# The FFN's down projection with tokens stationary over all 1024 features, and a final norm by token

### What does this kernel compute?

```python
x = x + CrossAttn(...)                                   # (tokens, 1024)
a, bgate = jnp.split(rmsnorm(x, g_ffn) @ w_ffn_in, 2, axis=-1)
x = x + (jax.nn.silu(a) * bgate) @ w_ffn_out             # (tokens, 2816) @ (2816, 1024)
y = rmsnorm(x, g_final)                                  # x / sqrt(mean(x*x) + 1e-6) * g_final
```

### Which lines change?

All 1024 features are done with tokens stationary, one unit a row block (so the weights are no longer repacked on the host). The two float32 feature blocks go. Eight units, not seven, have early buffers, the eighth in the place of `rb`; twelve units, not eleven, are prepared between the FFN's rows, and only the last two write the rest elsewhere. The final norm of the prompt is done token by token; the sample's sum is turned by eight products with a column of ones. The upper half of the prompt's output is stored first, then the lower half together with the sample. The diff without declarations and host code:

```diff
-EXTRA = 7
+EXTRA = 8
 THIGH = 13
-LATE = 12
+LATE = FB - 2
 EARLY = 3
...
             sp.dma_start(t["mem_v"], vnat[:, :, :]).then_inc(stored, 16)
             sp.dma_start(grow[:, :], t["g_rows"]).then_inc(small_in, 16)
             load_upto(UNITS - 1)
+            sp.wait_ge(y_half_made, 1)
+            sp.dma_start(t["y"][:, KB + W:YW], y_all[:, KB + W:YW]).then_inc(stored, 16)
             sp.wait_ge(y_made, 2)
-            sp.dma_start(t["y"][:, W:YW], y_all[:, W:YW]).then_inc(stored, 16)
+            sp.dma_start(t["y"][:, 0:KB + W], y_all[:, 0:KB + W]).then_inc(stored, 16)
             sp.wait_ge(stored, 8 * 16)
 
         @block.gpsimd
...
                     act.wait_ge(stored, 6 * 16)
                 if j >= THIGH:
                     act.wait_ge(used, DOWN + j - THIGH + 1)
-                width = D if j < TU - 1 else W
-                act.activation(flat_unit(down_high(j))[:, 0:width], flat_unit(down_raw(j))[:, 0:width], ACT.Copy).then_inc(hi_made, 1)
+                act.activation(down_high(j)[:, :, :], down_raw(j)[:, :, :], ACT.Copy).then_inc(hi_made, 1)
 
             def row_hi(f):
                 act.wait_ge(s_made, f + 1)
...
                     down_hi(DOWN_AT.index(f))
             row_hi(FB - 1)
             act.preload_act_table_set(LN_EXP)
-            for j in range(len(DOWN_AT), TU):
+            for j in range(len(DOWN_AT), FB):
                 down_hi(j)
-                if j == len(DOWN_AT) + 2:
-                    for n, (a, b) in enumerate(((0, W), (W, TM))):
+                if j == len(DOWN_AT) + 3:
+                    for n in range(2):
                         act.wait_ge(turned, n + 1)
-                        act.activation(x3t[:, a:b], bank[n][:, 0:b - a], ACT.Copy).then_inc(turned_made, 1)
-
-            for n, (a, b) in enumerate(((W, TM), (0, W))):
+                        act.activation(x4t[:, n * W:(n + 1) * W], bank[n][:, :], ACT.Copy).then_inc(turned_made, 1)
+
+            for n in range(2):
+                cols = slice(n * W, (n + 1) * W)
                 act.wait_ge(x4t_made, n + 1)
-                act.activation(x3t[:, a:b], x4t[:, a:b], ACT.Square, accum_out=row_ss[:, n:n + 1]).then_inc(row_ss_made, 1)
-            for d in range(TB, KB):
-                act.wait_ge(x4_made, 1 if d == TB else 3)
-                act.activation((ysum if d == TB else ysq)[:, :], xres[:, d, :], ACT.Square).then_inc(x4_sq, 1)
+                act.activation(dump[:, cols], x4t[:, cols], ACT.Square, accum_out=row_ss[:, n:n + 1]).then_inc(row_ss_made, 1)
+            act.wait_ge(row_ss_made, ROW_SUMS + 2)
+            act.wait_ge(bias_made, 1)
+            step(act.activation(row_root[:, :], row_ss[:, 1:2], ACT.Ln, scale=1.0 / D, bias=row_bias[:, 0:1]))
+            act.activation(row_root[:, :], row_root[:, :], ACT.Exp, scale=-0.5).then_inc(row_root_made, 1)
+            act.wait_ge(row_root_made, 1)
+            act.wait_ge(x4t_made, 3)
+            act.activation(y_all[:, KB + W:YW], y_all[:, KB + W:YW], ACT.Copy, scale=row_root[:, 0:1]).then_inc(y_half_made, 1)
             act.wait_ge(ss4_done, 1)
-            step(act.activation(rb4[:, :], bank[4][:, 0:NC], ACT.Ln, scale=1.0 / D, bias=eps[:, 0:1]))
-            act.activation(rb4[:, :], rb4[:, :], ACT.Exp, scale=-0.5).then_inc(rb4_made, 1)
-            act.wait_ge(ss4_done, 2)
-            step(act.activation(row_root[:, :], bank[5][:, 0:1], ACT.Ln, scale=1.0 / D, bias=row_bias[:, 0:1]))
-            act.activation(row_root[:, :], row_root[:, :], ACT.Exp, scale=-0.5).then_inc(rb4_made, 1)
-            act.wait_ge(rb4_made, 2)
-            act.wait_ge(x4t_made, 3)
-            step(act.activation(y_all[:, 0:W], x4t[:, 0:W], ACT.Copy, scale=row_root[:, 0:1]))
-            act.dma_start(t["y"][:, 0:W], y_all[:, 0:W]).then_inc(stored, 16)
+            step(act.activation(sroot[:, :], bank[4][:, 0:1], ACT.Ln, scale=1.0 / D, bias=eps[:, 0:1]))
+            act.activation(sroot[:, :], sroot[:, :], ACT.Exp, scale=-0.5).then_inc(row_root_made, 1)
 
         @block.vector
         def _(dve):
...
             def sample_part(j):
 
                 dve.wait_ge(*use_of(DOWN + j))
-                for k, half, at, width in UNIT_PIECES[j]:
-                    dve.wait_ge(s_made, k + 1)
-                    w = flat_unit(down_raw(j))[:, at:at + width]
-                    out = sacc[:, half * W:half * W + width]
-                    if k == 0:
-                        dve.tensor_scalar(out, w, s[:, k, OWN:NC], None, ALU.mult).then_inc(part_added, 1)
+                dve.wait_ge(s_made, j + 1)
+                if j:
+                    dve.wait_ge(part_added, added[0])
+                for half in range(2):
+                    cols = slice(half * W, (half + 1) * W)
+                    w, out = flat_unit(down_raw(j))[:, cols], sacc[:, cols]
+                    if j == 0:
+                        dve.tensor_scalar(out, w, s[:, j, OWN:NC], None, ALU.mult).then_inc(part_added, 1)
                     else:
-                        dve.wait_ge(part_added, added[0])
-                        dve.scalar_tensor_tensor(out, w, s[:, k, OWN:NC], out, ALU.mult, ALU.add).then_inc(part_added, 1)
-                    added[0] += 1
+                        dve.scalar_tensor_tensor(out, w, s[:, j, OWN:NC], out, ALU.mult, ALU.add).then_inc(part_added, 1)
+                added[0] += 2
 
             def down_part(j):
 
...
                 else:
                     dve.wait_ge(used, DOWN + j - LATE + 1)
                 dve.wait_ge(hi_made, len(SPLIT) + j + 1)
-                width = D if j < TU - 1 else W
-                dve.tensor_tensor(flat_unit(down_low(j))[:, 0:width], flat_unit(down_raw(j))[:, 0:width],
-                                  flat_unit(down_high(j))[:, 0:width].bitcast(F32), ALU.subtract).then_inc(lo_made, 1)
+                dve.tensor_tensor(down_low(j)[:, :, :], down_raw(j)[:, :, :], down_high(j)[:, :, :].bitcast(F32),
+                                  ALU.subtract).then_inc(lo_made, 1)
 
             dve.wait_ge(rbx_made, 2)
             for f in range(FB):
...
             row(FB - 1)
             row_lo(FB - 2)
             row_lo(FB - 1)
-            for j in range(len(DOWN_AT), TU):
+            for j in range(len(DOWN_AT), FB):
                 down_part(j)
 
-            for j in range(LATE, LATE + 3):
+            for j in range(LATE, FB):
                 sample_part(j)
             dve.wait_ge(turned_made, 2)
-            for m, (n, a, b) in enumerate(((1, W, TM), (0, 0, W))):
-                dve.wait_ge(down_done, m + 1)
-                dve.tensor_tensor(x4t[:, a:b], bank[6 + n][:, 0:b - a], x3t[:, a:b], ALU.add).then_inc(x4t_made, 1)
-            sample_part(TU - 2)
-            sample_part(TU - 1)
-            dve.wait_ge(down_done, 3)
-            dve.tensor_tensor(xres[:, TB, :], bank[2][:, 0:NC], xres[:, TB, :], ALU.add).then_inc(x4_made, 1)
-            dve.wait_ge(row_ss_made, ROW_SUMS + 2)
-            step(dve.tensor_tensor(row_sum[:, :], row_ss[:, 0:1], row_ss[:, 1:2], ALU.add))
-            dve.tensor_scalar(row_bias[:, :], row_sum[:, :], 1.0 / D, EPS, ALU.mult, ALU.add).then_inc(x4_sum, 1)
-
-            dve.wait_ge(turned, 3)
-            step(dve.tensor_reduce(sdown[:, :], pm[:, 0:2, :].rearrange("p b (k m) -> p (b k) m", k=4)[:, 0:TB, :], AX_X, ALU.add))
-            dve.tensor_tensor(xres[:, 0:TB, OWN:NC], xres[:, 0:TB, OWN:NC], sdown[:, :].unsqueeze(2), ALU.add).then_inc(x4_made, 1)
-            dve.wait_ge(x4_made, 2)
-            step(dve.tensor_tensor(ssqr[:, :].unsqueeze(2), xres[:, 0:TB, OWN:NC], xres[:, 0:TB, OWN:NC], ALU.mult))
-            step(dve.tensor_reduce(ssqr[:, 0:1], ssqr[:, :], AX_X, ALU.add))
-            dve.wait_ge(x4_sq, 1)
-            dve.tensor_tensor(ysum[:, OWN:NC], ysum[:, OWN:NC], ssqr[:, 0:1], ALU.add).then_inc(x4_sum, 1)
+            for n in range(2):
+                cols = slice(n * W, (n + 1) * W)
+                dve.wait_ge(down_done, n + 1)
+                dve.tensor_tensor(x4t[:, cols], bank[6 + n][:, :], x4t[:, cols], ALU.add).then_inc(x4t_made, 1)
             dve.wait_ge(small_in, 32)
             dve.wait_ge(x4t_made, 2)
-            dve.tensor_tensor(x4t[:, :], x4t[:, :], grow[:, :], ALU.mult).then_inc(x4t_made, 1)
-            dve.wait_ge(down_done, 4)
-            dve.tensor_tensor(xres[:, KB - 1, :], bank[3][:, 0:NC], xres[:, KB - 1, :], ALU.add).then_inc(x4_made, 1)
-            dve.wait_ge(rb4_made, 1)
-            dve.wait_ge(x4g_made, 3)
-            dve.tensor_tensor(y_all[:, TM:TM + 2 * NC].rearrange("p (k c) -> p k c", k=2), xg[:, TB:KB, :],
-                              rb4[:, :].unsqueeze(1).to_broadcast([P, 2, NC]), ALU.mult)
-            dve.tensor_scalar(y_all[:, TM + 2 * NC:YW].unsqueeze(2), xg[:, 0:TB, OWN:NC], rb4[:, OWN:NC], None, ALU.mult).then_inc(y_made, 1)
-            dve.wait_ge(rb4_made, 2)
-            dve.wait_ge(x4t_made, 3)
```

(96 more changed lines are left out.)

### What does the profiler show before the change?

The page is one execution under the profiler, slowest core; times in us unless marked ns, Lnnn a source line. Parts: engine busy times, 40 slices in busy tenths (PEclk is TensorE's granted clock), DMA queues, the critical chain, the costliest instruction groups (busy, mean ns, idle before and its releaser), DMA issues.

```text
span 361.5 us, 6067 instructions; the slowest of 8 cores (358.6 to 361.5 us)
## 1 busy us (share of the span) xinstructions
PE 352.2 (97%) x2536; PEld 331.9 (92%) x2536; DVE 191.7 (53%) x310; ACT 125.4 (35%) x214; POOL 32.0 (9%) x49
## 2 busy tenths in 40 slices
PE   5999999999999999999999999999999999999994
PEld 5999899888889999999999888999999999998894
DVE  1771189975003479722346664142368752699543
ACT  2756785074102297110024062003223321338012
POOL 1010031070000008100300000030000000000000
PEclk9899999999999999999999999999999999999999
DMA  6999983600005699855999998999999999990801
GB/s 148 303 334 323 318 277 101 199 0 2 0 0 208 187 299 194 221 195 206 299 328 341 295 324 269 339 294 293 341 323 335 295 306 297 297 296 2 286 5 59
DMA packets 24390, 82.59 MB, mean 228 GB/s; under 512 B 4249, under 2 KB 4761, under 8 KB 23339
## 3 DMA queue, kind: packets, MB, share of 16 engines
q1 hardware_dynamic: 23067, 78.14, 68.7%
q10 hardware_dynamic: 1296, 4.06, 3.8%
HBM read 78.98 MB, written 3.21 MB: 227 GB/s over the span
## 4 chain that ended last, share of the span: by engine, by line
PE 90%; DMA 5%; ACT 2%; DVE 1%; SPq 1%; issue 0%; ACTq 0%
PE pm L1142 38%; PE pm L1153 11%; PE pm L1245 4%; PE pm L1243 4%; PE pm L1244 4%; DMA raw<-in_weights 3%; PE pm L1463 2%; PE pm L1464 2%; PE pm L1465 2%; PE pm L1382 2%; PE pm L1497 2%; PE pm L1383 2%; PE pm L1384 2%; PE pm L1164 2%; PE pm L1302 2%; PE pm L1304 2%
## 5 line engine op out<-in xcount | busy, mean ns | idle before, releaser
L1142 PE MATMUL pm<-xg,raw 128*128 128x129 f32 x832 | 93.6, 274 | 0.0
L1142 PEld LDWEIGHTS pm<-xg,raw 128*128 128x128 f32 x832 | 93.2, 191 | 0.0
L490 ACT ACTIVATE w_hi<-raw 128x1024 fp32r<-128x1024 f32 x22 | 22.7, 1054 | 49.0 <-DMA raw<-in_weights 35.2
L746 DVE TENSOR_TENSOR w_lo<-raw,w_hi 128x1024 fp32r<-128x1024 f32 x20 | 25.3, 1278 | 8.1 <-ACT w_hi L490 7.9
L1074 DVE TENSOR_TENSOR ab<-pm,rb 128x258 f32<-128x258 f32 x22 | 9.3, 425 | 30.0 <-PE pm L1142 24.8
L699 ACT ACTIVATE ab<-ab 128x129 f32<-128x129 f32 x22 | 6.8, 312 | 50.3 <-DVE ab L1074 50.3
L1142 PE MATMUL pm<-xog,raw 128*128 128x129 f32 (+1 forms) x192 | 23.2, 278 | 0.0
L1142 PEld LDWEIGHTS pm<-xog,raw 128*128 128x128 f32 x192 | 22.7, 191 | 0.0
L1243 PE MATMUL pm<-w_hi,xp_hi 128*128 128x512 f32 x56 | 21.9, 391 | 0.0
L1245 PE MATMUL pm<-w_lo,xp_hi 128*128 128x512 f32 x56 | 21.8, 389 | 0.0
L1244 PE MATMUL pm<-w_hi,xp_lo 128*128 128x512 f32 x56 | 21.8, 389 | 0.0
(11 more groups left out here) (297 smaller groups left out, 685.8 us busy)
## 6 DMA issues: line engine op xcount, KB each, us to landing
raw<-in_weights SPq DMA_DIRECT2D x117, 512.0 KB, 7.8
extra<-in_weights ACTq DMA_DIRECT2D x7, 512.0 KB, 8.6
xp<-in_x_before SPq DMA_DIRECT2D x7, 448.0 KB, 10.1
xt<-in_x_rows SPq DMA_DIRECT2D x3, 1024.0 KB, 20.5
xt<-in_x_rows SPq DMA_DIRECT2D x2, 512.0 KB, 21.2
mem<-in_mem SPq DMA_DIRECT2D x1, 1024.0 KB, 6.5
kc<-in_cache_k SPq DMA_DIRECT2D x1, 1024.0 KB, 8.1
vc<-in_cache_v SPq DMA_DIRECT2D x1, 1024.0 KB, 9.4
```

The source lines that it names most:

```text
L490: act.activation(w_hi[high(m)][:, :, :], raw[n % NSLOT][:, :, :], ACT.Copy).then_inc(hi_made, 1)
L746: dve.tensor_tensor((w_hi[4 + n % 2] if n < 4 else w_lo[n % NSLOT])[:, :, :], raw[n % NSLOT][:, :, :], w_hi[high(m)][:, :, :].bitcast(F32) ...
L1142: last = pe.matmul(out, raw[u % NSLOT][:, k, :], x[:, k, cols], start=k == 0, stop=k == KB - 1)
```

### How long did it take before?

| what | before |
|---|---|
| time, median of 3 runs | 362.56 us |
| the profiled execution | 363.23 us, span 361.5 us |
| TensorE (PE) busy | 352.2 us, 97% |
| VectorE (DVE) busy | 191.7 us, 53% |
| ScalarE (ACT) busy | 125.4 us, 35% |
| DMA | 82.59 MB, mean 228 GB/s |
| granted TensorE clock, slowest core | 0.994 |

### What was expected?

TensorE was taken to bound the stage: ending 3.1 us earlier, with a tail about 1 us longer, it would save 1 to 2.3 us, likeliest 1.7 us, giving 360.8 us (358.8 to 363.6 us in 8 of 10 cases).

### Did it help?

The kernel now needs 0.51% less time.

| what | before | after |
|---|---|---|
| time, median of 10 runs each | 363.17 us | 361.0 us |
| ratio of the times | | 0.9949, 95% interval 0.9925 to 0.9973 |
| span of the profiled execution, slowest core | 361.5 us | 358.8 us |
| first product of the projection to the first sum behind it | 34.39 us | 31.70 us |
| from there to the issue of the last store | 3.38 us | 3.80 us |

The kernel became 0.5% faster: small, but clear of its uncertainty. The ratio is of the runs in which both halves of the cores kept their clock (7 before, 8 after); the other five took 382 to 419 us.

The account below looks back on a forecast made before the run.

Parts of the forecast that it names:

- 88 passes for two feature blocks: TensorE in the down projection: the change removes these passes, 7.5 + 2.6 us, which count in full.
- Where TensorE ends: End of the projection: 132 products take 30.4 us, eight transposes about 0.9 us; TensorE ends near 352.2 us, 3.1 us earlier.
- a late unit: VectorE behind the FFN: each of eight units needs 2.55 us, with a split of 1.15 us and two sample products of 0.70 us.
- unit 19: Late in the projection: VectorE has this unit split 1.7 us ahead of TensorE, just enough.
- the sample sum: VectorE's last sample products: done at 351.4 us, so the sum is there when TensorE ends.
- The way to the other side: VectorE's late units: at 3.0 us each TensorE waits at late splits, some 4 us more, ending at 364.5 us.
- The tail: After the projection: adding, scaling and the sample's chain grow by about 1 us; last store issued near 356.3 to 357.6 us.

### Why was the prediction right?

- **What bounds the stage.** The prediction said that TensorE works through the down projection without idle time and that its 88 passes for two feature blocks count in full. That holds: at the full clock the stage from the first product to the first sum went from 34.39 to 31.70 us, 2.7 us less on every core, and TensorE has no wait in it. This exchange of 88 float32 passes of 129 columns for 66 products that are 256 columns longer is the main cause of the gain; the new tail is not, as it grew. With TensorE's old work put back alone, the stage became 1.1 us and 0.9 us longer on two chips that granted less clock. There the time went from 392.74 to 393.98 us (1.24 of the 1.54 us gained) and, on the other chip, from 395.85 to 396.41 us, within the scatter of the runs. By the distance between its row blocks at the full clock, 1.497 against 1.40 us, it is worth 2.5 us, an estimate. No run of it at the full clock exists, and on the second chip 2 us of the difference from the kernel before stay unexplained.
- **Where TensorE ends.** The forecast was 352.2 us, from 132 products at 0.23 us and eight transposes; it ended at 352.3 us. It began 0.18 us earlier than put, though, and the row was 31.70 us long instead of 31.4 us: the products are 0.233 us apart, which makes 30.7 us of 132 and not 30.4 us. So the stage fell by 2.7 us instead of the 3.1 us forecast. The Trainium skill, in "TensorE: Matmul & The Clock Gate", section "Back-to-back issue gap", puts products of 512 columns 216 ns apart by themselves and 131 ns apart in a stream with weight loads; this trace is 8% above the first and far above the second, and 132 products at 216 ns would have given an estimate of 28.5 us.
- **Whether VectorE keeps up.** The forecast was that a late unit costs 2.55 us, unit 19 is ready 1.7 us before it is needed, and the sample sum is there at 351.4 us. Measured: 2.59 us a unit (1.14 us of it from a split's start to the next instruction's, against the 1.15 us put), 1.5 us, and 351.8 us. VectorE had its last rows 0.7 us earlier than forecast (325.2 us instead of 325.9 us) and lost 0.8 us waiting for ScalarE's high part of unit 12, behind a table load of 1.28 us that the sum left out.
- **How close it was.** The way to the other side was that VectorE is slower and TensorE waits for its splits. It did not happen, by a narrow margin: with one of TensorE's six products of a row block left out the stage was 31.3 us on all 16 cores that ran it, at mean clocks from 0.86 to 0.90, because VectorE's splits and sample products take that long. The changed kernel's 31.70 us is 0.4 us above this. So the kernel now has two engines that end nearly together. By these stages, cutting TensorE's work alone could bring at most 0.4 us at the full clock, and cutting VectorE's alone nothing, as TensorE waits for it nowhere; neither was run at that clock. With that product and nearly all of the sample's products on VectorE left out the stage fell to 28.0 to 28.5 us at a clock of 0.88 to 0.91.
- **The tail.** The forecast was about 1 us more. It grew from 3.38 to 3.80 us, 0.42 us more, and the last store was issued at 356.12 us, just ahead of the 356.3 to 357.6 us given. The term was sized too large: ScalarE's scaling of half the prompt (354.73 to 355.45 us) and VectorE's scaling of the other half (354.87 to 355.62 us) run beside the sample's second product, and nearly all that stands in the row is the sample's chain (16 passes with ones in 1.84 us, three small steps, the second product, a second root).
- **The time.** The forecast was 360.8 us, 1.7 us under the 362.56 us known then; it measured 361.0 us, by the ratio 1.9 us less (0.51% of 363.17 us, and 1.0 to 2.7 us by its interval). That the number came so close is partly luck. The forecast's own terms, 3.1 us less 1 us, gave 2.1 us rather than the 1.7 us it took as likeliest; by the traces they are 2.7 us less 0.4 us, 2.3 us. So the stage gave 0.4 us less than forecast and the tail cost 0.6 us less, which nearly cancel; and what follows the issue of the last store, which the sum took as unchanged, fell by some 0.4 us, from 2.95 to 2.57 us as a mean of the cores. VectorE's tenths don't enter, as it ended ahead of TensorE. The span of the slowest core fell by 2.7 us, and the times are too scattered to tell that from 1.7 us.

### What carries over to other kernels?

When work is moved so that the bounding engine gets less and a second one more, write down for each late unit when it is ready and when it is needed; here a stage of 31.7 us was rescheduled on a margin of 0.4 us. To find the floor of the second engine, cut the first engine's work: if the stage then has the same length on every core, whatever the clock, and the trace shows the first engine waiting for the second, the second sets it. Compare engine exchanges at the same granted clock, since the exchange itself can change the clock.

### What did the runs show of the hardware?

- A pass whose moving operand has one column is as dear as one with 129. The 16 passes with ones took 1.84 us in a row and the 66 passes with 129 columns 7.53 us; from start to start it is 0.112 us in both. The Trainium skill, in "TensorE: Matmul & The Clock Gate", section "LDWEIGHTS (loading the stationary operand)", lets the time of a weight load follow from its columns, by an estimate 107 ns for 128; the trace agrees in that the pass doesn't get shorter with its moving columns, and is 5% above the figure. That the load sets the distance is argued, not shown by a run.
- On two chips that granted less clock, the work in the stage changed how much was granted. With the changed kernel's rows of 512-column products alone, the granted clock fell from 1.00 (its upper level, 2.4 GHz) to 0.81, between its two levels of 1.2 and 2.4 GHz, after 12 to 17 us at 1.00, and stayed there for 9 to 15 us. The same rows with a narrower upper half and float32 products of 129 columns between them kept 1.00 to the end of the stage, 27 us and more. The stages' mean clock was 0.88 to 0.91 against 0.96 to 0.99, on all cores of both chips. An exchange worth 2.5 us at the full clock by the estimate was worth 0.9 to 1.1 us there. What in the work decides is not shown: the FFN ahead of the stage, float32 products of 129 columns, ran at 0.81 on the same chips.
